# Moving the convolution operand, the taps and three stage entries of a two-block transformer kernel

## What was changed

AH and AL move into the region where the keys KT and the values V live, and BH and BL into the region of the first operand XH, XL; tiles that later take the place of AH or BH move along. The last of the four attention turns is written out: in it ScalarE makes the eight pieces of AH at steps 8 and 9 of the schedule of the turn, and VectorE makes AL after the last product with the values. The taps of a turn's first chunk are made at the end of the turn before (for turn 0, between the multiplications of "cc"). The entries into "cc", "gates" and "co" wait for all evictions but the newest, and the second panel waits for that one. The turn of the last values comes behind the first panel of "cu".

```diff
-        AH = place(ra2, "AH", [P, KC, T], F32R)
-        AL = place(ra2, "AL", [P, KC, T], F32R)
...
+        BH = place(ra2, "BH", [P, KC, T], F32R)
+        BL = place(ra2, "BL", [P, KC, T], F32R)
...
-        BH = place(rb3, "BH", [P, KC, T], F32R)
-        BL = place(rb3, "BL", [P, KC, T], F32R)
+        AH = place(rb3, "AH", [P, KC, T], F32R)
+        AL = place(rb3, "AL", [P, KC, T], F32R)
...
+            def last_owner(name):
+
+                prev = ORDER[ORDER.index(name) - 1]
+                return {"both": "act"}.get(OWNER[prev], OWNER[prev])
 
             def enter(name):
 
                 prev = ORDER[ORDER.index(name) - 1]
                 if OWNER[prev] != OWNER[name]:
                     for who in ("act", "dve"):
-                        pe.wait_ge(freed[who], LETGO[name][who])
...
+                        pe.wait_ge(freed[who], LETGO[name][who] - (who == last_owner(name)))
+
+            def entered(name):
+
+                if OWNER[ORDER[ORDER.index(name) - 1]] != OWNER[name]:
+                    pe.wait_ge(freed[last_owner(name)], LETGO[name][last_owner(name)])
...
+                if head:
+                    for p in range(SLOTS):
+                        panel(name, p, p, rhs, ready, kc=kc, **kw)
+                        if p == 0:
+                            head()
                     first = SLOTS
...
                         for j in range(SLOTS):
+                            if first == 0 and j == 1:
+                                entered(name)
                             panel(name, j, i * SLOTS + (first + j), rhs, ready, kc=kc, **kw)
...
-            v_turn(1, HEADS - 1)
-            stage("cu", a_conv, mix, wide=CONV_HALF)
+            stage("cu", a_conv, mix, wide=CONV_HALF, head=lambda: v_turn(1, HEADS - 1))
             stage("cc", a_conv, mix, wide=CONV_HALF)
...
+                        if half == 1:
+                            entered("gates")
...
+                    if last and s in (NU, NU + 1):
+                        act.wait_ge(qk_done, HEADS * QB)
+                        act.wait_ge(freed["dve"], LETGO["co"]["dve"])
+                        for k in halves()[s - NU]:
+                            go(AH[:, k], U[:, k, META:N], ACT.Copy).then_inc(a_hi, 1)
+
+            with act.Fori(0, 3) as i:
+                gate_turns(i)
+            gate_turns(3, last=True)
             act.wait_ge(panel_done, FIRST["co"])
-            act.wait_ge(freed["dve"], LETGO["co"]["dve"])
-            for k in range(KC):
-                go(AH[:, k], U[:, k, META:N], ACT.Copy).then_inc(a_hi, 1)
...
+            with dve.Fori(0, 3) as i:
                 for j in range(2):
...
+                    multiplied(i * 2 + j, j)
+            dve.wait_ge(freed["dve"], LETGO["cc"]["dve"] + 1)
+            conv(0, 0, first=True)
+            for j in range(2):
+                multiplied(6 + j, j)
...
-                    if s in (0, 5):
-                        conv(s // 5)
-
-
+                    if s == 5:
+                        conv(i, 1)
+                if not last:
+                    conv(i + 1, 0)
+
+            with dve.Fori(0, 3) as i:
+                gate_turns(i)
+            gate_turns(3, last=True)
+            dve.wait_ge(pv_done, HEADS * QB)
             for k in range(KC):
                 dve.wait_ge(a_hi, A_USE["conv"] + k + 1)
                 tt(AL[:, k], U[:, k, META:N], AH[:, k].bitcast(F32), ALU.subtract).then_inc(a_lo, 1)
```

More of the change, by code:

```diff
@@ L174, in two_blocks @@
         ra2 = again(r_a, a0)
-        AH = place(ra2, "AH", [P, KC, T], F32R)
-        AL = place(ra2, "AL", [P, KC, T], F32R)
[L177 to L181, removed]
+        BH = place(ra2, "BH", [P, KC, T], F32R)
+        BL = place(ra2, "BL", [P, KC, T], F32R)
+        OUT = place(again(r_a, a0), "OUT", [P, QB, D])
         r_b = region(4 * (HEADS * N + 5 * D))
@@ L197, in two_blocks @@
         rb4 = again(r_b, b0)
-        OUT = place(rb4, "OUT", [P, QB, D])
+        RP = place(rb4, "RP", [P, 4, T])
+        IP = place(rb4, "IP", [P, 4, T])
+        TH = place(rb4, "TH", [P, 4, T])
+        VT2 = place(again(r_b, b0 + 4 * (KC + 6) * T), "VT2", [P, 2, T])
         r_q = region(4 * KC * T + 64)
@@ L205, in two_blocks @@
         YA = place(rq2, "YA", [P, 4, T])
-        L = [place(again(r_q, q0), "L0", [P, 2, 2, T]), place(again(r_a, a0 + 4 * 8 * T), "L1", [P, 2, 2, T])]
+        L = [place(again(r_q, q0), "L0", [P, 2, 2, T]), place(again(r_b, b0 + 4 * 8 * T), "L1", [P, 2, 2, T])]
         r_x = region(4 * KC * N)
@@ L389, in cols, with halves @@
             return ap.rearrange("p (a n) -> p a n", a=2) if w == N else ap
+        def halves(kc=KC):
+            return range(kc // 2), range(kc // 2, kc)
         def conv_cols(c):
@@ L614, in panel @@
                     last.then_inc(panel_done, 1)
-            def halves(kc=KC):
-                return range(kc // 2), range(kc // 2, kc)
+            def last_owner(name):
+                prev = ORDER[ORDER.index(name) - 1]
+                return {"both": "act"}.get(OWNER[prev], OWNER[prev])
             def enter(name):
@@ L623, in enter, with stage @@
                     for who in ("act", "dve"):
-                        pe.wait_ge(freed[who], LETGO[name][who])
-            def stage(name, rhs, ready, late=0, sums=None, then=None, together=False, kc=KC, **kw):
+                        pe.wait_ge(freed[who], LETGO[name][who] - (who == last_owner(name)))
+            def entered(name):
+                if OWNER[ORDER[ORDER.index(name) - 1]] != OWNER[name]:
+                    pe.wait_ge(freed[last_owner(name)], LETGO[name][last_owner(name)])
+            def stage(name, rhs, ready, late=0, sums=None, then=None, together=False, head=None, kc=KC, **kw):
                 enter(name)
@@ L638, in stage @@
                         panel(name, p, p, rhs, ready, kc=kc)
+                    first = SLOTS
+                if head:
[3 more added lines that the diff above has]
+                            head()
                     first = SLOTS
@@ L1140, in _, with gate_turns @@
             act.wait_ge(p_padded, 1)
-            with act.Fori(0, 4) as i:
+            def gate_turns(i, last=False):
                 def stage_q(u):
@@ L1542, in _, with conv, tap, seen @@
             dve.wait_ge(freed["act"], LETGO["cc"]["act"])
-            with dve.Fori(0, 4) as i:
-                for j in range(2):
-                    after("cc", i * 2 + j)
-                    u = conv_cols(i * 2 + j)
-                    tt(u, u, PJ[:, slot_of("cc", j), :, 0:CONV_HALF], ALU.mult).then_inc(freed["dve"], 1)
+            def conv(i, j, first=False):
+                c = i * 2 + j
+                def tap(t):
+                    return VEC[:, 0, bass.ds(c + (V_CW + t * KC), 1)]
+                def seen(t):
+                    return U[:, bass.ds(c, 1), META - 2 + t:N - 2 + t].rearrange("p o n -> p (o n)")
+                if not first:
+                    dve.wait_ge(freed["dve"], i * 2 + (LETGO["gates"]["dve"] - 1 + j))
+                ts(CT[:, j], seen(2), tap(2), None, ALU.mult).then_inc(conv_step, 1)
+                for t in (1, 0):
+                    dve.wait_ge(conv_step, i * 6 + (3 * j + 2 - t))
+                    stt(out=CT[:, j], in0=seen(t), scalar=tap(t), in1=CT[:, j], op0=ALU.mult, op1=ALU.add).then_inc(conv_step, 1)
+            def multiplied(c, j):
+                after("cc", c)
+                u = conv_cols(c)
+                tt(u, u, PJ[:, slot_of("cc", j), :, 0:CONV_HALF], ALU.mult).then_inc(freed["dve"], 1)
+            with dve.Fori(0, 3) as i:
+                for j in range(2):
+                    multiplied(i * 2 + j, j)
[3 more added lines that the diff above has]
+                multiplied(6 + j, j)
             dve.wait_ge(mask_ready, 2 * QB)
```

## What the kernel has to compute

```python
q, k, v, qi, ki, wi, cu, cb, cc, ga, gb = jnp.split(proj, PROJ_SPLITS, axis=-1)
y_attn = dsa_attention(q, k, v, qi, ki, wi)  # 8 heads of 128, reshaped; keys chosen by the index scores
y_attn = y_attn.reshape(b, l, ATTN_WIDTH) @ w_attn_out[i]
y_conv = (cb * short_conv(cc * cu, conv_w[i])) @ w_conv_out[i]
mixed = jax.nn.sigmoid(ga) * y_attn + jax.nn.sigmoid(gb) * y_conv
h = h + mixed @ w_out[i]
```

## Baseline

| what | value |
|---|---|
| time, median of 3 runs | 1605.16 us (1604.99 to 1608.69) |
| time of the profiled execution | 1604.62 us |
| its span in the profile | 1602.9 us |
| TensorE matmul busy | 1564.5 us (98%) |
| VectorE busy | 814.9 us (51%) |
| ScalarE busy | 385.6 us (24%) |
| GpSimd busy | 925.6 us (58%) |
| mean granted clock of TensorE | 0.994 of full speed |
| chain that ended last, share of TensorE | 85% |
| stage "cu" | about 213.5 to 259.9 us |
| stage "cc" | about 261.0 to 307.4 us |
| stage "gates" | about 308.8 to 508.0 us |
| stage "co" starts | about 510.1 us |

### Its profile

How to read it: one execution, slowest core, us unless ns; L and a number is a source line. 1 busy time by engine, 2 the same in 40 slices (tenths; PEclk the granted TensorE clock), 3 DMA queues, 4 the chain that set the end, 5 groups by cost and what they waited for, 6 DMA issues and landing times.

```text
span 1602.9 us, 23269 instructions
## 1 busy us (share of the span) xinstructions
PE 1564.5 (98%) x7900; PEld 1299.7 (81%) x7900; DVE 814.9 (51%) x1154; ACT 385.6 (24%) x767; POOL 925.6 (58%) x545
## 2 busy tenths in 40 slices
PE   7999999999999999999999999999999999999998
PEld 5779999887777888888888888777877887888886
DVE  4357840234435165543243245878735772673575
ACT  4121110033334012210010013455544330220122
POOL 4645556534443667666665666653446765666663
PEclk8999999999999999999999999999999999999999
DMA  6223233322222433333333333221222333333322
GB/s 194 80 66 92 81 91 82 89 60 59 65 65 64 152 93 104 93 92 104 93 94 102 92 92 104 88 71 53 63 69 66 92 92 95 102 92 99 98 79 92
DMA packets 267029, 142.59 MB, mean 89 GB/s; under 512 B 6382, under 2 KB 263686, under 8 KB 266838
## 3 DMA queue, kind: packets, MB, share of 16 engines
q1 hardware_dynamic: 264757, 139.23, 29.8%
q10 hardware_dynamic: 2208, 2.49, 0.5%
HBM read 137.38 MB, written 4.19 MB: 88 GB/s over the span
## 4 chain that ended last, share of the span: by engine, by line
PE 85%; DVE 8%; issue 3%; ACT 2%; DMA 0%; DVEq 0%; ACTq 0%; SPq 0%
PE PS L612 64%; PE PS L610 12%; PE PS L870 1%; PE PS L782 1%; PE PS L763 1%; ACT T L1380 1%; DVE T L1920 1%; DVE CT L1565 1%; PE PS L716 1%; DVE PS L1916 1%; PE PS L961 1%; PE PS L773 1%; DVE T L1941 1%; PE PS L915 1%; DVE AL L1595 0%
## 5 line engine op out<-in xcount | busy, mean ns | idle before, releaser
L546 POOL TENSOR_SCALAR WH<-RAW 128x1024 fp32r<-128x1024 f32 (+1 forms) x259 | 281.4, 1086 | 633.0 <-DMA RAW<-in_w_in_dram 291.3
L548 POOL TENSOR_TENSOR WL<-RAW,WH 128x1024 fp32r<-128x1024 f32 (+1 forms) x259 | 629.3, 2430 | 21.6
L612 PE MATMUL PS<-BH,WH 128*128 128x512 f32 x928 | 366.5, 395 | 2.3 <-POOL WL L548 1.9
L612 PE MATMUL PS<-BL,WH 128*128 128x512 f32 x928 | 361.8, 390 | 0.0
L612 PE MATMUL PS<-BH,WL 128*128 128x512 f32 x928 | 361.6, 390 | 0.0
L612 PE MATMUL PS<-AH,WH 128*128 128x512 f32 x528 | 206.9, 392 | 4.1 <-DVE AL L1595 2.1
L612 PEld LDWEIGHTS PS<-BH,WH 128*128 128x128 f32 x928 | 174.4, 188 | 44.0 <-issue 5.4
L612 PE MATMUL PS<-AL,WH 128*128 128x512 f32 x528 | 205.8, 390 | 1.8 <-DVE AL L1595 1.4
L612 PE MATMUL PS<-AH,WL 128*128 128x512 f32 x528 | 205.5, 389 | 0.0
L612 PEld LDWEIGHTS PS<-BH,WL 128*128 128x128 f32 x928 | 174.5, 188 | 36.8 <-issue 1.4
L612 PEld LDWEIGHTS PS<-BL,WH 128*128 128x128 f32 x928 | 174.5, 188 | 36.6
(11 more groups left out here) (310 smaller groups left out, 1922.1 us busy)
## 6 DMA issues: line engine op xcount, KB each, us to landing
RAW<-in_w_in_dram SPq DMA_DIRECT2D x89, 512.0 KB, 3.5
RAW<-in_w_ff_up_dram SPq DMA_DIRECT2D x44, 512.0 KB, 3.7
RAW<-in_w_gate_dram SPq DMA_DIRECT2D x22, 512.0 KB, 3.7
RAW<-in_w_up_dram SPq DMA_DIRECT2D x22, 512.0 KB, 3.7
RAW<-in_w_down_dram SPq DMA_DIRECT2D x16, 512.0 KB, 4.0
RAW<-in_w_ff_down_dram SPq DMA_DIRECT2D x16, 512.0 KB, 4.1
RAW<-in_w_out_dram SPq DMA_DIRECT2D x10, 512.0 KB, 4.1
RAW<-in_w_conv_out_dram SPq DMA_DIRECT2D x8, 512.0 KB, 4.0
```

Source lines behind the costliest of these rows:

```text
L546: nc.gpsimd.tensor_scalar(WH[:, slot, 0:kc], RAW[:, slot, 0:kc], 1.0, 1.0, ALU.mult, ALU.mult).then_inc(w_hi, 1)
L548: nc.gpsimd.tensor_tensor(WL[:, slot, 0:kc], RAW[:, slot, 0:kc], WH[:, slot, 0:kc].bitcast(F32), ALU.subtract).then_inc(w_ready, 1)
L612: last = mm(bank_of(name, i)[0:rows], w[:, w_at, k, 0:rows], a[:, k, :], start=st, stop=sp_)
```

## On the chip

The edit saved 0.89% of the run time.

The changed kernel took 1592.35 us (median of 4 runs, 1592.03 to 1595.9), the kernel before in the same runs 1606.93 us (1604.99 to 1611.07): a ratio of 0.9911, with a 95% interval of 0.9885 to 0.9937. The profiled execution took 1592.63 us, its span is 1590.9 us (1602.9 before), 12.0 us shorter.

What follows compares the result with a forecast made beforehand. TensorE, busy 98% of the span, was taken as the bound; its waits of 0.9 + 1.2 + 1.4 + 3.9 + 3.5 = 10.9 us, 10.3 taken as won, gave 1605.2 - 10.3 = 1594.9 us, range 1593.4 to 1597.5.

Steps and rivals of the forecast that it cites:

- the sum of the listed waits as all that there is to win: From 205 to 519 us, only TensorE's gaps can be won back: waits of 10.9 us, 10.3 taken as won.
- The entries: Entries into second and third convolution projections wait only for the older eviction (1.2, 1.4 us); last values' turn moves (0.9 us).
- The taps: Between logits of units 0 and 1; moved into VectorE's idle time ahead of unit 0, they end four waits, 3.9 us.
- The operand: Convolution's low part starts near 503, not 509.24, ends near 511; panel work needs its last piece near 513; 3.5 us.
- The way to a slower kernel: ScalarE's high parts (about 4.3 us) delay the last attention units, moved taps hold up unit 0: 1609.5 us; slower 0.02.
- Little should be given back: After the stage TensorE has no gap up to 552 us and later stages keep their work, so the gain stays.

## Looking back

### Why the prediction came out too high

The forecast was 1594.9 us, with a range from 1593.4 to 1597.5; the kernel took 1592.35 us. The direction held, and so did the reason given for each of the three gains; the price of a stop was set too low.

**The step that failed: the sum of the listed waits as all that there is to win.** The prediction added the idle times that the profile puts down to waits of TensorE in the stretch, 0.9 + 1.2 + 1.4 + 3.9 + 3.5 = 10.9 us, and took 10.3 of them. The stretch gave 13.43 us. In the profile a matmul of this kernel with 512 columns lasts 0.39 us, but in a running stream the next starts 0.23 us after it. An idle time is counted from the end of the last matmul, so each stop hides another 0.16 us of lost stream in the busy time, and the first step behind a stop is about 0.1 us longer (0.30 to 0.34 us). One stop shows it: at the entry into the stage "co" the step between starts was 2.49 us in place of 0.23, a loss of 2.26, and the next step was 0.30; the list said 2.10 us. Nine listed stops at some 0.26 us make 2.3 us. A tenth one, in the first panel of "co", is not in the list at all: its steps were 0.39 and 0.34 in place of 0.23 us, a loss of 0.27. With the 10.9 this gives 13.5. In the stage "gates" alone TensorE's idle time fell by 3.89 us and its busy time, for the same matmuls, by another 1.09. With 13.4 in place of 10.3 the forecast would have been 1605.2 - 13.4 = 1591.8 us. The Trainium skill, page "Perfetto Trace Analysis", section "Tensor Engine Instruction (MATMUL, LD_WEIGHTS)", says that the profiler estimates a matmul's end instead of observing it. The trace fits this: the ends lie 0.16 us behind the start of the next matmul.

**The main cause of the outcome** is that TensorE no longer stops between 205 and 530 us. Three experiments show it. With the entry edits alone in the kernel before, the gates began 4.07 us earlier; with the taps alone put back, the changed kernel lost 5.26 us and took 1597.21 us; with the convolution operand alone made late again, it lost 4.38 us and took 1596.3 us. Together this is 3.88 + 5.26 + 4.38 = 13.5 us, the first counted like the others where the feed-forward layer begins.

**The entries** (shorter waits and the later turn of the last values; 3.5 us of the sum): the reason was right, the size too small. They brought 4.07 us.

**The taps** (said to fit into VectorE's idle time at the end of a turn; 3.9 us of the sum): the reason was right, the size too small. Where the second turn starts, they take 0.49 + 0.75 + 0.75 us there and leave 5.91 us free. The gates became 4.98 us shorter.

**The operand** (the low part was to start near 503 us of the old time, end near 511 and be in time; 3.5 us of the sum): the reason was right, the size too small. It starts at 493.79 us, which is near 503 in the old time, and takes 4.89 us in place of 7.94, so it ends before "co" begins. The gain was 4.38 us. Exchanging the homes of the two operands in memory is what allows it, by the order of the program: the operand used to lie on the first operand of the gates' panels, which is read until their last matmul, and now lies on keys and values, which die before it. The exchange by itself, without the early operand, moved no start in this stretch by more than 0.2 us.

**The way to a slower kernel** (ScalarE's 4.3 us of high parts delay the last units, and the moved taps hold up the first unit of a turn): didn't happen. The two groups of four parts, 2.18 us each, stand where ScalarE waited anyway, and TensorE has no wait behind them. The taps end 5.91 us ahead of the logits that they were to hold up.

**"Little should be given back":** true as far as work goes. But the last 40 matmul records took 7.67 us in the profile after, where they took 6.27 before, which is 1.40 us of the 13.8 won by then. The work and the pause ahead of it (2.60 us) are the same; the granted clock isn't, with a mean of 0.59 after and 0.73 before.

### What to carry to other kernels

To price a stop of a pipelined engine, read the step from the start of the last instruction to that of the next, and take off the normal step; the idle time in a list of waits is too low a price, here 10.9 for 13.4 us. A serial chain on a helper engine is best moved to where that engine idles, and an operand for the next stage belongs on memory that dies before the current stage ends. Many small gaps can be priced one by one from a trace where the noise of the times (1601.57 to 1610.92 us for one kernel) hides each of them.

### What the runs showed of the hardware

**The clock at the end varies from execution to execution.** TensorE waits 2.60 us for the last sum, ahead of the closing matmuls, in all six traces. Three stretches of closing matmuls follow, of the kernel before, of the changed kernel and of the kernel before with only the two homes exchanged (the stretch, its length, busy time and instructions of PE, PEld, DVE, ACT and POOL, then the granted clock, the DMA share and GB/s):

```profile
1592.20:1593.30 1.10, 1.07 (x10) 1.07 (x11) 0.38 (x1) 0.47 (x1) 0.00 (x0) 1.00 0.00 0
1593.30:1598.50 5.20, 5.20 (x32) 4.97 (x31) 1.46 (x2) 2.55 (x3) 0.00 (x0) 0.67 0.36 146
```

```profile
1578.50:1580.40 1.90, 1.83 (x9) 1.83 (x10) 0.41 (x2) 0.51 (x1) 0.00 (x0) 0.50 0.00 0
1580.40:1586.20 5.80, 5.80 (x33) 5.60 (x32) 1.46 (x2) 2.27 (x3) 0.00 (x0) 0.61 0.22 90
```

```profile
1591.70:1597.30 5.60, 4.73 (x40) 4.35 (x40) 2.63 (x4) 3.16 (x4) 0.00 (x0) 1.00 0.20 83
```

At a clock of 1.00 (2.4 GHz) throughout, the 40 records take 4.7 us; where it falls to 0.50 (1.2 GHz) partway, 6.3; where it has fallen before they begin, 7.7. The kernel before with the entry edits alone (0.59 over this stretch) falls into the group of the changed kernel, and the changed kernel with the operand made late (0.73) into that of the kernel before. So up to 3 us of the end depend on when the clock falls. What makes it fall sooner or later after the same pause, no run here shows.

**VectorE's time for one operation can depend on GpSimd.** The same tap operation, with two inputs in SBUF, took 0.75 us where GpSimd was nearly idle (busy 0.26 of 2.4 us, changed kernel) and 2.61 us while it split weights (kernel before); the tap with one such input took 0.49 and 1.32 us in these two places. The eight low parts of the convolution took 4.89 us with GpSimd busy for 1.84 of 4.90 us, and the eight of the attention behind them 10.48 us with GpSimd busy for 7.05 of 10 us. Beside the first eight it was GpSimd that lost time: one of its splits took 2.73 us there, and 1.04 us ten microseconds earlier. The Trainium skill, page "GPSIMD Engine Reference", section "Specifications", says that the two engines share their interfaces to SBUF and contend when VectorE reads two inputs from there or works in a 2-port mode. The trace agrees for the two inputs: an operation that adds to the residual with one of its two inputs in PSUM took 0.69 us on average over 48 of them (689 ns on the page of the kernel before, 688 after), though GpSimd worked beside 33 of the 48. Which mode the tap with one input used, no run shows.
